# Differential attention on TensorE: the order of the work, taken in pairs of steps

**Profiler page.** How to read it: one execution, slowest core, us unless ns; L and a number is a source line. 1 busy time by engine, 2 the same in 40 slices (tenths; PEclk the granted TensorE clock), 3 DMA queues, 4 the chain that set the end, 5 groups by cost and what they waited for, 6 DMA issues and landing times.

```text
span 2438.4 us, 52119 instructions; the slowest of 8 cores (2430.0 to 2438.4 us)
## 1 busy us (share of the span) xinstructions
PE 2112.4 (87%) x16914; PEld 1197.8 (49%) x16914; DVE 1363.9 (56%) x3298; ACT 1606.7 (66%) x2116; POOL 151.0 (6%) x282
## 2 busy tenths in 40 slices
PE   2689899759889889889988988998899888989999
PEld 1333333336456446545644654564465456554444
DVE  2668788875556555555655555565555556353121
ACT  2777777635776777777677777777777777992000
POOL 1110000000000100100010010001000000000000
PEclk8889999979999999999999999999999999999999
DMA  6552111001000200200020010001000000433665
GB/s 145 174 67 42 31 33 33 27 14 19 6 6 8 21 8 8 23 6 6 8 21 8 8 23 3 8 8 21 8 6 8 4 8 8 75 99 109 230 228 181
DMA packets 102928, 106.54 MB, mean 44 GB/s; under 512 B 53731, under 2 KB 87948, under 8 KB 102668
## 3 DMA queue, kind: packets, MB, share of 16 engines
q1 hardware_dynamic: 45772, 69.13, 8.9%
q0 software_dynamic: 52288, 17.30, 6.9%
q10 hardware_dynamic: 4608, 16.78, 1.7%
HBM read 86.93 MB, written 33.57 MB: 49 GB/s over the span
## 4 chain that ended last, share of the span: by engine, by line
PE 60%; DVE 17%; issue 12%; ACT 7%; DMA 2%; DVEq 1%; ACTq 0%; POOL 0%; SPq 0%; POOLq 0%
PE ps L575 13%; PE ps L548 11%; PE ps L493 10%; PE ps L511 10%; PE ps L597 9%; DVE zf L863 3%; ACT pt L725 3%; PE ps L438 3%; DVE ps L1006 2%; DVE gf L893 2%; PE ps L502 2%; DVE uu L822 1%; PE ps L459 1%; DVE uu L814 1%; ACT a L675 1%
## 5 line engine op out<-in xcount | busy, mean ns | idle before, releaser
L725 ACT ACTIVATE pt<-ps 128x1024 bf16<-128x1024 f32 (+3 forms) x1152 | 1074.9, 957 | 311.9 <-PE ps L549 171.2
L575 PE MATMUL ps<-Vh,pt 128*128 128x129 bf16 x8448 | 690.3, 223 | 6.9 <-ACT accs L711 2.5
L575 PEld LDWEIGHTS ps<-Vh,pt 128*128 128x128 bf16 x8448 | 547.7, 99 | 191.8 <-issue 99.7
L548 PE MATMUL ps<-qT,kT 64*128 64x512 bf16 (+3 forms) x1152 | 431.6, 375 | 59.6 <-ACT pt L725 56.7
L549 PE MATMUL ps<-qT,kT 64*128 64x512 bf16 (+3 forms) x1152 | 434.6, 377 | 0.0
L511 PE MATMUL ps<-wvg,xT 128*128 128x256 bf16 x2048 | 282.4, 275 | 31.3 <-DVE gf L893 27.4
L493 PE MATMUL ps<-xT,wqk 128*128 128x512 bf16 x1024 | 296.6, 395 | 14.5 <-ACT rq L686 7.3
L1006 DVE TENSOR_TENSOR ps<-ps,biasT 128x512 f32<-128x512 f32 (+1 forms) x312 | 184.2, 595 | 159.9 <-PE ps L549 158.5
L511 PEld LDWEIGHTS ps<-wvg,xT 128*128 128x128 bf16 x2048 | 174.7, 98 | 123.7 <-issue 103.8
L597 PE MATMUL ps<-wo,mixc 128*128 128x512 bf16 x1024 | 221.3, 379 | 0.1
L548 PEld LDWEIGHTS ps<-qT,kT 64*128 64x128 bf16 x1152 | 106.9, 93 | 209.3 <-issue 118.3
(11 more groups left out here) (100 smaller groups left out, 2166.3 us busy)
## 6 DMA issues: line engine op xcount, KB each, us to landing
xa<-x SPq DMA_DIRECT2D x16, 1024.0 KB, 6.0
mixc<-mixscr SPq DMA_DIRECT2D x8, 2048.0 KB, 11.4
xres<-x SPq DMA_DIRECT2D x32, 512.0 KB, 7.3
out<-ores ACTq DMA_DIRECT2D x32, 512.0 KB, 5.3
mixscr<-ylb SPq DMA_DIRECT2D x64, 128.0 KB, 1.8
mixscr<-yat SPq DMA_DIRECT2D x64, 128.0 KB, 1.8
wl<-w_in POOLq DMA_DIRECT2D x16, 256.0 KB, 6.2
wqk<-w_in POOLq DMA_DIRECT2D x16, 256.0 KB, 7.2
```

The costliest lines, as they stand in the source:

```text
L548: e.matmul(ps[:, b, c0:512], kT[h % 2][0:64, kb * 128:(kb + 1) * 128], qT[h % 2][0:64, qc * 512 + c0:(qc + 1) * 512], start=True, stop=True)
L575: r = e.matmul(ps[:, 4 + a // 3, o0:o0 + 129], pt[f % NPT][:, comp, j * 128:(j + 1) * 128], Vh[h % 2][:, kb, 0:129], start=(kb == 0 and a ...
L725: e.activation(out=pt[g % NPT][:, :, c0:512], in_=ps[:, b:b + 2, c0:512], func=AF.Exp).then_inc(sem["a_exp"], 1)
```

**Timings so far.**

| | us |
|---|---|
| time, median of 3 runs | 2438.94 (2436.5 to 2472.89) |
| profiled execution, its own time | 2440.0 |
| its span (slowest core; cores 2430.0 to 2438.4) | 2438.4 |
| TensorE matmul busy in the span | 2112.4 (87%) |
| VectorE busy | 1363.9 (56%) |
| ScalarE busy | 1606.7 (66%) |

**Task.**

```python
def diff_attention(q, k, v, rel_bias, lam):      # q,k (B,S,H,2,64), v (B,S,H,128); S = 4096, H = 8
    ...
        s1 = jnp.einsum("bhqd,bhkd->bhqk", q1i, k1) * scale + bias     # T5 bias, causal mask
        s2 = jnp.einsum("bhqd,bhkd->bhqk", q2i, k2) * scale + bias
        p1 = jax.nn.softmax(jnp.where(mask, s1, NEG_INF), axis=-1)
        p2 = jax.nn.softmax(jnp.where(mask, s2, NEG_INF), axis=-1)
        p = (p1 - lam * p2).astype(vt.dtype)
        return jnp.einsum("bhqk,bhkv->bhqv", p, vt)

def reference(x, ...):
    h = rms_norm(x, norm_gain);  z = h @ w_in               # 1024 -> 6144
    y_lru = rg_lru(conv(x_lru), ...) * silu(g_lru)          # group A, width 1024
    q, k = rms_norm(zq), rms_norm(zk)                       # per head and component
    att = rms_norm(diff_attention(q, k, zv, rel_bias, lam)) * (1 - lam_init)
    y_att = att * silu(g_att)                               # group B, 8 heads of 128
    return x + concat([y_lru, y_att]) @ w_out
```

**Modification.** Pairs of steps.

TensorE takes two steps at a time. In a turn of its loop it does the scores of steps g and g+1, the fill of slot g, the weighted sums of steps g-2 and g-1, and the fill of slot g+1. The table of fills is made anew: a "qk" unit is 4 + 4 matmuls, the first half in an odd slot (after the weighted sums, where it takes a PSUM bank anew), the second in the next even slot (after the next scores); a "vg" unit is spread over four slots of 4 matmuls of 256 columns; an "ss" or a "turn" has an odd slot, with nothing in the even one behind it. 16 qk rows, 16 ss rows, 32 vg rows and 8 turns fill the 72 pairs of a head. ScalarE's and VectorE's orders follow: the logarithm for an "ss" comes one step later, the bias of an odd step comes ahead of the eviction of projections, that of an even step behind it. Nothing is added to or taken from the arithmetic.

```diff
-def plan(wide_from):
...
-    for i in range(NST):
-        each = 2 if has_bias(i) else (4 if i >= wide_from else 3)
...
+def slot_table():
+    rows = []
+    for u in range(16):
+        rows.append([("qk", u, 0, 4), ("qk", u, 4, 8)])
+        if u >= 1:
+            rows.append([("ss", u - 1)])
+    for w in range(16):
+        rows += [[("vg", w, 0, 4), ("vg", w, 4, 8)], [("vg", w, 8, 12), ("vg", w, 12, 16)]]
+        if w == 0:
+            rows.append([("ss", 15)])
     due = sorted(((last_step(p) + YLAG[p]) % NST, p) for p in range(8))
     slot, turn = {}, {}
+    for i in range(1, NST, 2):
+        inside = bool(rows) and rows[0][0][0] == "vg" and rows[0][0][2] == 8
+        if due and due[0][0] <= i and not inside:
             turn[i] = due.pop(0)[1]
             continue
+        if rows:
+            for x, job in enumerate(rows.pop(0)):
+                slot[i + x] = job
+    assert not rows and not due and max(slot) < NST
+    return slot, turn
...
-            for g in range(NG + 2):
-                if g < NG:
...                    scores of g, fill of g
-                if g >= 2:
...                    weighted sums of g - 2
+            def scores(g):
...
+            def fill(g):
...
+            def weighted(f):
...
+            for g in range(0, NG + 2, 2):
                 if g < NG:
+                    scores(g)
+                    scores(g + 1)
+                    fill(g)
                 if g >= 2:
+                    weighted(g - 2)
+                    weighted(g - 1)
+                if g < NG:
+                    fill(g + 1)
...
-                h, i = divmod(g, NST)
-                if h < 7 and SLOT.get(i, ("",))[0] == "ss":
+                h, i = divmod(g - 1, NST)
+                squared = 0 <= h < 7 and SLOT.get(i, ("",))[0] == "ss"
+                if squared:
                     ln(h + 1, SLOT[i][1])
...
+            def bias_add(g):
...
+                if g < NG and g % 2 == 1:
+                    bias_add(g)
...                z_evict or vg_evict of slot g - 1
+                if g < NG and g % 2 == 0:
+                    bias_add(g)
```

More of the change, by code:

```diff
@@ L72, in last_step @@
     return h * NST + sum(4 * ORDER[x] + 4 for x in range(p + 1)) - 1
-def plan(wide_from):
-    units = [("qk", u) for u in range(16)] + [("vg", w) for w in range(16)]
-    squares = []
+def slot_table():
[8 more added lines that the diff above has]
+            rows.append([("ss", 15)])
     due = sorted(((last_step(p) + YLAG[p]) % NST, p) for p in range(8))
     slot, turn = {}, {}
-    cur, done, ready = None, 0, 0
-    for i in range(NST):
-        each = 2 if has_bias(i) else (4 if i >= wide_from else 3)
-        if cur is None and due and due[0][0] <= i and i >= ready:
+    for i in range(1, NST, 2):
+        inside = bool(rows) and rows[0][0][0] == "vg" and rows[0][0][2] == 8
+        if due and due[0][0] <= i and not inside:
             turn[i] = due.pop(0)[1]
-            ready = i + 1
             continue
[L90 to L119, removed]
+        if rows:
[3 more added lines that the diff above has]
+    return slot, turn
 SLOT, TURN = slot_table()
@@ new lines, in scores @@
+            def scores(g):
+                h, i = divmod(g, NST)
+                qc, kb = STEPS[i]
+                c0 = c0_of(qc, kb)
+                b = (g % 2) * 2
+                if i == 0:
+                    e.wait_ge(sem["v_qk"], 16 * (h + 1))
+                if g >= 2:
+                    e.wait_ge(sem["a_exp"], g - 1)
+                e.matmul(ps[:, b, c0:512], kT[h % 2][0:64, kb * 128:(kb + 1) * 128], qT[h % 2][0:64, qc * 512 + c0:(qc + 1) * 512], start=True, stop=True)
+                e.matmul(ps[:, b + 1, c0:512], kT[h % 2][64:128, kb * 128:(kb + 1) * 128],
+                         qT[h % 2][64:128, qc * 512 + c0:(qc + 1) * 512], start=True, stop=True).then_inc(sem["p_s"], 1)
@@ new lines, in fill @@
+            def fill(g):
+                h, i = divmod(g, NST)
+                job = SLOT.get(i, ("",)) if h < 7 else ("",)
+                if g in Y_STEP:
+                    turn_y(Y_STEP[g])
+                elif job[0] == "qk":
+                    unit_qk(h + 1, job[1], job[2], job[3])
+                elif job[0] == "ss":
+                    unit_ss(h + 1, job[1])
+                elif job[0] == "vg":
+                    unit_vg(h + 1, job[1], job[2], job[3])
+            def weighted(f):
+                h, i = divmod(f, NST)
+                qc, kb = STEPS[i]
+                t = 8 * h + CHUNK_OF[i]
+                e.wait_ge(sem["a_exp"], f + 1)
+                if i == 0:
+                    e.wait_ge(sem["v_vv"], 16 * (h + 1))
+                    if h < 2:
+                        e.wait_ge(sem["v_one"], h + 1)
+                for j in range(max(0, kb - 4 * qc), 4):
+                    for comp in range(2):
+                        a = j * 2 + comp
+                        if kb == 0 and t and a in (0, 3):
+                            e.wait_ge(sem["v_acc"], 2 * (t - 1) + 1 + a // 3)
+                        elif kb == 0 and t and a == 6:
+                            e.wait_ge(sem["a_acc"], t)
+                        o0 = (a % 3) * 129
+                        r = e.matmul(ps[:, 4 + a // 3, o0:o0 + 129], pt[f % NPT][:, comp, j * 128:(j + 1) * 128], Vh[h % 2][:, kb, 0:129],
+                                     start=(kb == 0 and a % 3 == 0), stop=(kb == 4 * qc + j), skip_group_check=True)
+                r.then_inc(sem["p_pv"], 1)
@@ L725, in _ @@
                     e.activation(out=pt[g % NPT][:, :, c0:512], in_=ps[:, b:b + 2, c0:512], func=AF.Exp).then_inc(sem["a_exp"], 1)
-                h, i = divmod(g - 1, NST)
-                if 0 <= h < 7 and SLOT.get(i, ("",))[0] == "ss":
+                if squared:
                     rsq(h + 1, SLOT[i][1])
@@ L981, in _ @@
                     gate_write(0, w - 2)
+            def bias_add(g):
+                qc, kb = STEPS[g % NST]
+                b = (g % 2) * 2
+                c0 = c0_of(qc, kb)
+                if kb < 4 * qc - 1:
+                    return
+                if kb == 4 * qc - 1:
+                    cc0, wdt, bc0 = 0, 128, 128
+                else:
+                    cc0, wdt, bc0 = c0, min(256, 512 - c0), 0
+                e.wait_ge(sem["p_s"], g + 1)
+                e.tensor_tensor(out=ps[:, b:b + 2, cc0:cc0 + wdt], in0=ps[:, b:b + 2, cc0:cc0 + wdt],
+                                in1=biasT[:, g // NST, bc0:bc0 + wdt].unsqueeze(1).to_broadcast([128, 2, wdt]), op=ALU.add).then_inc(sem["v_b"], 1)
             running = []
```

**After the run.** The kernel now needs 0.92% less time.

The changed kernel takes 2415.25 us against 2438.94 us before; the ratio is 0.9908 (95% interval 0.9893 to 0.9923), by that ratio some 22 us faster. Executions in which the cores of one die ran at a lower granted clock and took longer (2552.82 us for one of the changed kernel) are left out of the ratio. The profiled execution's span is 2412.0 us.

What follows compares the result with a forecast made beforehand. The prediction took TensorE to set the attention stage's pace, 1.485 us a step; 2439 us less 100 for saved switches plus 15 for new waits gave about 2354 us, range 2300 to 2420.

Steps and rivals of the forecast that it cites:

- The saved switches: Attention stage, TensorE: a pair pays 0.11 and 0.09 us once instead of twice, about 100 us in seven heads.
- the price of the new waits: Attention: uneven work and scores of g+3 awaiting the exponential of g+1 cost about 2 us a head, 15 in all.
- How busy the engines are: Attention, per head: ScalarE needs some 167 us, TensorE about 176 us plus its waits, so the two come close.
- The last head: Attention's last head: near ScalarE's pace, so pairing gives little there; no size given.
- The strongest way to the other side: Attention pairs: ScalarE-TensorE lockstep, 0.7 us more at bias and sum-of-squares pairs, 25 us a head; about 2500 us, slower 0.10.

**Why the prediction missed the size.**

The change made the kernel 22 us faster (2415.25 us); 85 us was forecast (2354 us). The range given, 2300 to 2420 us, holds the time only at its upper end, and the outcome given a chance of 0.70, faster by over 2%, did not come.

**The saved switches were right.** The prediction said that TensorE loses 0.11 us when it goes from the scores, on 64 rows, to matmuls on 128 rows, and 0.09 us on the way back, and that a pair pays once for two steps: 14 us a head. Measured, the gaps are 0.10 to 0.11 and 0.098 to 0.099 us. With the exponentials cut to 128 columns in both kernels, two single steps of the last head took 1.76 us and a pair 1.55, and that head fell by 11.6 to 14.3 us over the cores when taken in pairs. The Trainium skill, "TensorEngine Tiling (Array Packing)", section "Key Properties", states that changing the tiling mode drains TensorE. The trace agrees: there is a gap of about 0.1 us at each change between 64-row scores and 128-row matmuls, and one of 0.014 us between two 64-row scores that do not wait.

**The step that failed was the price of the new waits, 2 us a head.** The main cause of the small gain is the place of the second scores. They must wait for the exponential of two steps before, and TensorE takes its matmuls in the order written, so the projections and weighted sums behind them wait as well: in the timeline of one pair the second scores started 0.67 us late, at 1031.02, and the projections, which need no exponential, only behind them at 1031.34. The gap between the two scores of a pair is 27.3 us a head; TensorE's recorded wait for exponentials rose from 6.4 to 21.2 us a head. The waits elsewhere, above all those ahead of the pieces of the next head's projections, fell by 16.9 us, which the prediction had not counted either. All waits together rose from 39.5 to 49.9 us a head, 10.4 in place of 2, and took back most of the 14.4.

That the wait at the second scores is the cause was shown from two sides. With exponentials of 128 columns in both kernels, the paired one was 169 us faster than the one in single steps, where with whole exponentials it was 22 us faster. And with nothing changed but that a piece of the next head's projections, which waits for no exponential of this pair, was put between the two scores, the paired kernel took 2325.75 us, 90 us less, although it has some 10 us of switches more a head.

**How busy the engines are was the wrong place to look for that price.** The prediction compared sums over a head, some 167 us on ScalarE and 176 on TensorE plus its waits, said that the two come close, and set 2 us without working it out from a round of the loop. But ScalarE was idle for 0.37 us a step before and after; it had time. What counted was which work of TensorE could run while one exponential ended, and in the pair as written there was none between the two scores. The prediction did say that the scores of step g+3 wait for the exponential of step g+1, but not that the projections and the weighted sums behind them wait with them.

**The last head was said to give little; it lost 6.5 us.** The last of the eight heads has no projections beside it. It went from 143.3 to 149.8 us. The gap between the two scores of a pair is 34.3 us there, more than in the other heads, and with nothing to put between them it stayed 34.2 us in the kernel that took 2325.75 us. With exponentials of 128 columns the same head became faster by pairing, so the loss comes with the length of the exponentials. ScalarE's idle time before exponentials there rose from 13.5 to 19.9 us, nearly all of it now before the first step of a pair (18.5 us; 6.7 before). The next pair's first scores stand behind 16 weighted sums there instead of 8, which fits, but no run took that apart.

**The strongest way to the other side named lockstep of ScalarE and TensorE within a pair, and put it on the bias adds near the diagonal and on the sums of squares of the projections.** Lockstep it was, but the two places were not what mattered most. ScalarE's idle time before steps with bias went from 17.6 to 16.3 us a head, and with projections between the scores 90 us came back while all bias adds and all sums of squares stood in the same pairs. The new table, which says what part of the projections goes with which step and puts more of them into pairs with bias, cost nothing: with it and single steps on TensorE the kernel took 2436.44 us, the time of the kernel before (ratio 0.9989 to 1.0011).

The sum with the measured sizes: 7 x (-14.4 + 10.4) + 6.5 = -21.5 us, against the 22 us measured.

**What to carry to other kernels.**

When work of one kind is put together to save switches, look at what the second piece waits for, and at what stands behind it in the engine's order: a saving of 0.1 us a switch is lost if the second piece stops the queue for 0.4 us on average while independent work stands behind it. Put the work that waits for nothing between the piece that can start and the piece that must wait, even at the price of a switch: that made this kernel 112 us faster than the one with single steps, about 34 us of it by switches and the rest by waits. When two engines feed each other, price a new order by the waits of one round of the loop and not by the engines' sums of busy time: here both had idle time before and after.

**What was not expected of the hardware.**

Two full exponentials back to back take 1.94 us where one takes 1.02: 0.10 us of each length overlaps with the next. The Trainium skill, "ScalarE: Activation LUTs", section "What ACT_TABLE_LOAD costs", states about 93 ns for the overlap of back-to-back activations, and the trace agrees. So an order that lets ScalarE run twice without a stop gains 0.1 us each time, at unchanged idle time: in the first seven heads ScalarE was idle for 54 us a head before and after the change, while the overlaps of its neighbouring instructions rose from 10.9 to 14.4 us a head.
